# Key rows of an attention layer split into high and low parts before the transpose, by ScalarE and GpSimd

**Trace summary.** How to read it: one execution, slowest core, us unless ns; L and a number is a source line. 1 busy time by engine, 2 the same in 40 slices (tenths; PEclk the granted TensorE clock), 3 DMA queues, 4 the chain that set the end, 5 groups by cost and what they waited for, 6 DMA issues and landing times.

```text
span 2811.4 us, 42849 instructions
## 1 busy us (share of the span) xinstructions
PE 2725.0 (97%) x14784; PEld 2373.5 (84%) x14784; DVE 1898.9 (68%) x2726; ACT 1501.2 (53%) x2987; POOL 1077.1 (38%) x956
## 2 busy tenths in 40 slices
PE   7999999999999999979999989999999999999999
PEld 7998989989898999967887778888888888888887
DVE  6777787777778787775776666555555555666655
ACT  5666666666666666654454434444444444344443
POOL 5633334243333424331000444444443444444443
PEclk9999999999999999989999999999999999999999
DMA  8742424243242423224455986666667976666663
GB/s 267 265 138 91 156 96 160 92 145 112 97 150 96 150 96 133 92 90 144 168 173 193 357 330 239 236 236 266 265 242 283 350 286 234 232 235 238 237 237 131
DMA packets 181808, 544.09 MB, mean 194 GB/s; under 512 B 14736, under 2 KB 88208, under 8 KB 136592
## 3 DMA queue, kind: packets, MB, share of 16 engines
q1 hardware_dynamic: 180016, 541.25, 52.8%
q10 hardware_dynamic: 1632, 0.79, 0.1%
HBM read 470.81 MB, written 71.17 MB: 193 GB/s over the span
## 4 chain that ended last, share of the span: by engine, by line
PE 81%; issue 7%; DVE 5%; ACT 3%; DMA 3%; POOL 1%; SPq 1%; ACTq 0%; POOLq 0%; DVEq 0%
PE banks L2159 21%; PE banks L2135 21%; PE banks L417 17%; PE banks L662 5%; PE banks L559 4%; PE banks L561 4%; PE banks L634 3%; PE banks L821 2%; PE banks L664 2%; PE banks L509 2%; DVE mx L578 1%; ACT p_all L601 1%; ACT pt_hi L643 1%; DVE p_all L623 1%; DMA u_factors<-y_stage 1%
## 5 line engine op out<-in xcount | busy, mean ns | idle before, releaser
L2135 PE MATMUL banks<-u,w 128*128 128x512 f32 x2688 | 614.6, 390 | 3.0 <-issue 2.3
L417 PE MATMUL banks<-w_hi,u_ring 128*128 128x384 f32 x2048 | 589.9, 348 | 10.9 <-DVE u_ring L1311 4.3
L2135 PEld LDWEIGHTS banks<-u,w 128*128 128x128 f32 x2688 | 505.4, 188 | 109.2 <-issue 3.3
L2159 PE MATMUL banks<-w,a_hi 128*128 128x512 f32 x1792 | 553.6, 390 | 7.1 <-DVE y L2057 7.1
L1900 POOL TENSOR_TENSOR w<-w_raw,w 128x1024 fp32r<-128x1024 f32 x96 | 246.2, 2578 | 559.5 <-DVE a_lo L2038 281.6
L601 ACT ACTIVATE p_all<-banks,bias 128x1024 f32<-128x1024 f32 (+7 forms) x384 | 331.6, 866 | 182.7 <-DVE bias L581 116.2
L2159 PEld LDWEIGHTS banks<-w,a_hi 128*128 128x128 f32 x1792 | 337.4, 188 | 77.6 <-issue 7.4
L417 PEld LDWEIGHTS banks<-w_hi,u_ring 128*128 128x128 f32 x2048 | 376.4, 189 | 15.6 <-issue 9.7
L2159 PE MATMUL banks<-w,a_lo 128*128 128x512 f32 x896 | 349.4, 390 | 0.0
L447 POOL TENSOR_TENSOR qk_rs<-qk_var,minus_half 128x4 f32<-128x4 f32 x128 | 129.4, 1011 | 564.3 <-DVE qk_var L441 564.3
L417 PE MATMUL banks<-w_lo,u_ring 128*128 128x384 f32 x1024 | 344.9, 337 | 0.0
(11 more groups left out here) (151 smaller groups left out, 4730.5 us busy)
## 6 DMA issues: line engine op xcount, KB each, us to landing
u<-u_factors SPq DMA_DIRECT2D x224, 1024.0 KB, 9.5
u_ring<-u_scratch SPq DMA_DIRECT2D x112, 1024.0 KB, 5.2
w_raw<-in_mlp_w SPq DMA_DIRECT2D x128, 512.0 KB, 6.7
u_scratch<-u_ring SPq DMA_DIRECT2D x16, 1024.0 KB, 5.0
u_factors<-q_hi SPq DMA_DIRECT2D x23, 512.0 KB, 4.4
u_factors<-q_lo SPq DMA_DIRECT2D x23, 512.0 KB, 4.5
w_raw<-in_a_w_in SPq DMA_DIRECT2D x90, 128.0 KB, 4.6
p_all<-in_x SPq DMA_DIRECT2D x16, 512.0 KB, 5.9
```

Of the source, the lines that this page charges most:

```text
L417: last = pe.matmul(proj[:, 0:3 * HD], u[:, part, kt, :], w[:, kt, :], start=(kt == 0 and part == 0 and w is w_hi), stop=(kt == KT - 1 and ...
L2135: last = pe.matmul(banks[:, UP_BANKS[p] + f, :], w[:, 2 * k2 + k, f * P:(f + 1) * P], u[:, :, part, k, :], start=(STARTS[p] and k2 == 0 an ...
L2159: last = pe.matmul(banks[:, DOWN_BANKS[p] + t, :], a[:, p % 2, f, t * P:(t + 1) * P], b[:, f, :], start=(STARTS[p] and f == 0 and a is a_h ...
```

**Starting point.**

| what | before |
|---|---|
| time, median of 3 runs | 2813.56 us (2813.12 to 2814.98) |
| the profiled execution: time, span | 2813.21 us, 2811.4 us |
| busy over the span: TensorE, VectorE, ScalarE, GpSimd | 97%, 68%, 53%, 38% |
| 400 to 700 us: TensorE, VectorE, ScalarE, GpSimd busy | 293.44, 229.20, 199.60, 115.03 us of 300 |
| 700 to 1000 us: TensorE busy | 293.60 us of 300 |
| 1500 to 2811 us (MLP): TensorE busy | 1289.68 us of 1311 |
| granted TensorE clock, mean | 0.992 |
| 10 to 1260 us, TensorE waiting for `o_sum` of VectorE (L682) | 9.2 us in 7 waits |
| the same, for `pt_lo` of VectorE (L649) | 7.5 us in 3 waits |
| the same, for `p_all` of ScalarE (L601) | 6.5 us in 7 waits |
| the same, for `p_all` of VectorE (L623) | 3.2 us in 2 waits |

**Task.**

```python
def rms_norm(x, g):
    y = x * lax.rsqrt(jnp.mean(x * x, axis=-1, keepdims=True) + EPS)
    return y * g

def diff_attention(h, w_in, q_g, k_g, ...):          # h: 1 x 2048 x 1024, float32
    q, k, v = jnp.split(h @ w_in, 3, axis=-1)
    q = rms_norm(q.reshape(B, S, 8, 2, 64), q_g)     # 8 heads, 2 maps, 64 wide
    k = rms_norm(k.reshape(B, S, 8, 2, 64), k_g)
    v = v.reshape(B, S, 8, 128)
    # for each block of 128 queries, chunk-causal:
    s = jnp.einsum('bqhmd,bshmd->bhmqs', qi, k) * 64 ** -0.5
    p = jax.nn.softmax(jnp.where(mask, s, -jnp.inf), axis=-1)
    pd = p[:, :, 0] - lam * p[:, :, 1]
    return jnp.einsum('bhqs,bshe->bqhe', pd, v)
# layer: x + rms_norm(diff_attention(...)) @ w_out, then a squared-ReLU MLP
# (1024 -> 4096 -> 1024) with its own norm and residual
```

**Modification.** The product of the norm is parted: GpSimd writes the queries twice as before, and the keys once into a new tile `k_row`. At the head of ScalarE's next step it rounds `k_row` into the high half of the keys in `qk_nat`; GpSimd then subtracts, and writes the low half beside it. TensorE turns high and low together, and waits for the low half. The turned keys go to `k_s` with one copy by ScalarE, and VectorE's subtraction for the keys is gone.

```diff
+    k_row = sb("k_row", [P, 2, DH])
     def act_keep_qkv(act, n):
         if n >= 2:
-            act.wait_ge(qk_normed, n - 1)
+            act.wait_ge(k_normed, n - 1)
     def pool_norm_qk(pool, n):
         pool.wait_ge(qk_rs_set, n + 1)
         if n:
             pool.wait_ge(qk_turned, n)
         pool.tensor_tensor(
-            qk_nat[:, :, :, :],
-            qkv[:, n % 2, 0:2 * HD].rearrange("p (g d) -> p g d", g=4).unsqueeze(2)
-            .to_broadcast([P, 4, 2, DH]),
-            qk_rs[:, :].unsqueeze(2).unsqueeze(3).to_broadcast([P, 4, 2, DH]),
+            qk_nat[:, 0:2, :, :],
+            qkv[:, n % 2, 0:HD].rearrange("p (g d) -> p g d", g=2).unsqueeze(2)
+            .to_broadcast([P, 2, 2, DH]),
+            qk_rs[:, 0:2].unsqueeze(2).unsqueeze(3).to_broadcast([P, 2, 2, DH]),
             ALU.mult).then_inc(qk_normed, 1)
+        if n:
+            pool.wait_ge(k_row_lo_set, n)
+        pool.tensor_tensor(
+            k_row[:, :, :], qkv[:, n % 2, HD:2 * HD].rearrange("p (g d) -> p g d", g=2),
+            qk_rs[:, 2:4].unsqueeze(2).to_broadcast([P, 2, DH]), ALU.mult).then_inc(k_normed, 1)
+
+    def act_high_k(act, n):
+        act.wait_ge(k_normed, n + 1)
+        if n:
+            act.wait_ge(qk_turned, n)
+        act.activation(qk_nat[:, 2:4, 0, :].bitcast(F32R), k_row[:, :, :], ACT.Copy).then_inc(k_row_hi_set, 1)
+
+    def pool_low_k(pool, n):
+        pool.wait_ge(k_row_hi_set, n + 1)
+        pool.tensor_tensor(qk_nat[:, 2:4, 1, :], k_row[:, :, :], qk_nat[:, 2:4, 0, :], ALU.subtract)\
+            .then_inc(k_row_lo_set, 1)
     def pe_turn_qk(pe, n):
         pe.wait_ge(qk_normed, n + 1)
+        pe.wait_ge(k_row_lo_set, n + 1)
     def dve_turned_qk(dve, n):
         dve.scalar_tensor_tensor(q_lo[:, :, rows], turned(slot, 0), g_q[:, :],
                                  q_hi[:, :, rows].bitcast(F32), ALU.mult, ALU.subtract)\
            .then_inc(q_lo_set, 1)
-        dve.tensor_tensor(k[low, :, rows], turned(slot, 1, low), k[low, :, rows].bitcast(F32), ALU.subtract)\
-           .then_inc(k_lo_set, 1)
         # gpsimd: prologue, small_step and big_step, first thing
+            if n - 1 < ALL:
+                pool_low_k(pool, n - 1)
         # scalar: first_step, small_step and big_step, first thing
+            if n - 1 < ALL:
+                act_high_k(act, n - 1)
```

More of the change, by code:

```diff
@@ L339, in attention_engines @@
         sem("v_hi_set"), sem("v_lo_set"), sem("qk_normed"), sem("qk_turned"))
-    q_hi_set, k_hi_set, q_lo_set, k_lo_set = (
-        sem("q_hi_set"), sem("k_hi_set"), sem("q_lo_set"), sem("k_lo_set"))
+    k_normed, k_row_hi_set, k_row_lo_set = sem("k_normed"), sem("k_row_hi_set"), sem("k_row_lo_set")
+    q_hi_set, k_set, q_lo_set = sem("q_hi_set"), sem("k_set"), sem("q_lo_set")
     scored, piece_max, bias_set, exp_done = (
@@ L445, in pool_factor_qk @@
         if n:
-            pool.wait_ge(qk_normed, n)
+            pool.wait_ge(k_normed, n)
         pool.tensor_tensor(qk_rs[:, :], qk_var[:, :], minus_half[:, :], ALU.pow).then_inc(qk_rs_set, 1)
@@ L490, in wait_slot @@
         else:
-            pe.wait_ge(k_lo_set, last[1] + 1)
+            pe.wait_ge(q_lo_set, last[1] + 1)
     def wait_rows_used(pe, t, n):
@@ L525, in act_turned_qk @@
         act.activation(q_hi[:, :, rows], turned(slot, 0), ACT.Copy, scale=g_q[:, :]).then_inc(q_hi_set, 1)
-        act.activation(k_s[hp % 2][:, :, rows], turned(slot, 1), ACT.Copy).then_inc(k_hi_set, 1)
+        act.activation(k_s[hp % 2][:, :, rows], turned(slot, 1), ACT.Copy).then_inc(k_set, 1)
     def dve_turned_qk(dve, n):
         hp, j = split(n)
-        slot, rows, low = slot_of("qk", n), slice(j * P, (j + 1) * P), slice(DH, P)
-        k = k_s[hp % 2]
-        dve.wait_ge(k_hi_set, n + 1)
+        slot, rows = slot_of("qk", n), slice(j * P, (j + 1) * P)
+        dve.wait_ge(k_set, n + 1)
         dve.scalar_tensor_tensor(q_lo[:, :, rows], turned(slot, 0), g_q[:, :],
@@ L545, in pe_scores @@
                 pe.wait_ge(u_lo_set, NT)
-            pe.wait_ge(k_lo_set, a + 1)
+            pe.wait_ge(k_set, a + 1)
             pe.wait_ge(q_lo_set, a + 1)
@@ L905, in act_keep_u2 @@
         if t == 0 and n == 0:
-            act.wait_ge(qk_normed, ALL)
+            act.wait_ge(k_normed, ALL)
             act.wait_ge(v_lo_set, ALL)
@@ L1086, in gpsimd @@
                 low_weights(pool, 1, 0)
+            if j:
+                pool_low_k(pool, j - 1)
             pool_factor_qk(pool, j)
@@ L1165, in scalar @@
                 high_u(j + 1)
+            if j:
+                act_high_k(act, j - 1)
             if j == 0:
```

**Effect.** The edit cost 1.4% of the run time.

The changed kernel takes 2856.55 us (median of 4 runs, 2854.22 to 2858.84) against 2814.02 us for the kernel before: a ratio of 1.0143, 95% interval 1.013 to 1.0155, 42.5 us slower. Its profiled execution has a span of 2856.8 us, against 2811.4 us.

A forecast was written before the change was run, and what follows sets the result against it. TensorE, busy 293.44 of 300 us, was taken as the bound where the change acts. 8 us for big steps, plus 2 at head ends, less 2 in prologue and small steps: 2813.6 + 8 = 2821.5 us, range 2807 to 2841.

The forecast's parts named there:

- The lateness in a big step: Big steps on ScalarE and VectorE: late keys start the exponential and `o_sum` 0.7 to 0.8 us late.
- the big steps' term: 56 big steps: chain 0.3 us longer each, TensorE's slack takes half or more, leaving 56 x 0.15, 8 us slower.
- 2 us at the ends of heads: Ends of heads: some 2 us added to the time.
- 2 us won in the prologue and the small steps: Prologue and small steps: 2 us less, since VectorE's relief from its subtraction counts there.
- The way to the other side: Head ends: TensorE's 19.9 us of waits on VectorE shrink, big steps absorb the late rounding; near 2807 us.

**Why the prediction was wrong.**

The measured time is 2856.6 us, the forecast was 2821 us with a range from 2807 to 2841 us. It was right that the kernel gets slower, and by late exponentials; the size was wrong. The main cause of the 42.5 us: at the head of each step ScalarE, which works in order, waits for key rows that GpSimd has only just made (185.5 us in 125 waits from 10 to 1260 us), and holds back the exponentials and `o_tmp` that VectorE, and then TensorE, need. That wait and a copy put alone into the kernel before made it 2868.0 us against 2816.2 us. With TensorE's wait for the low half taken out and ScalarE's left, the changed kernel still took 2852.4 us; with both taken out (GpSimd rounding in ScalarE's place) it took 2807.8 us, so the work added on GpSimd costs nothing by itself. In these two kernels TensorE turned the queries twice, in place of queries and keys, so their scores are wrong. Taking out ScalarE's wait alone does not help (2870.5 us): VectorE's combination then comes earlier and runs into GpSimd's subtraction for the low half (1.57 us where it is 0.46), and TensorE waits for that 48.7 us in all.

- **The lateness in a big step: the mechanism was right, the size holds for another step.** The forecast worked out, for step 13 of a head (steps 0 to 15, the big ones from 8), that the exponential and `o_sum` start 0.7 to 0.8 us late, because the keys come at the end of a GpSimd chain of about 2.2 us. That step's exponential started 2.14 us behind the power in the kernel before (707.59 to 709.73) and starts 2.56 us behind it in the changed one, 0.42 us late; `o_sum` is 0.66 us late. Changed kernel, step 13:

```profile
733.95 1.01 POOL L448 TENSOR_TENSOR qk_rs<-qk_var,minus_half 128x4 f32<-128x4 f32 x1 [6.02 <-DVE qk_var L442]
...
735.61 0.40 POOL L462 TENSOR_TENSOR k_row<-rows,qk_rs 128x128 f32<-128x128 f32 x1
...
736.51 1.11 ACT L616 ACTIVATE p_all<-banks,bias 128x1024 f32<-128x1024 f32 x1
```

  The keys are written 2.06 us behind the start of the power, `o_tmp` starts 0.22 us behind the copy and the exponential 0.25 us behind `o_tmp`, where the forecast had added some 0.37 us each time. In the smaller steps the lateness is larger: 0.95, 0.82 and 0.70 us in steps 9 to 11, since the exponential had started earlier there and now starts 2.56 us behind the power in all. That this comes near the forecast's 0.7 to 0.8 us is luck. The sizes of the operations were about right: 0.61, 0.40 and 0.46 us on GpSimd, forecast as 0.65, 0.46 and 0.46, and 0.31 us on ScalarE, forecast as 0.37.

- **The step that failed first: the big steps' term, 56 steps at 0.15 us.** It was made of a lateness less the 0.43 us that VectorE wins back, and half of the rest was to vanish in TensorE's slack. Measured between TensorE's turns, the steps from 7 to 15 cost 22.6 us in seven heads, 0.46 us for each of 49 steps, where the forecast allowed 8 us. The exponentials of steps 9 to 15 are 0.55 us late in the mean, so nearly all of the lateness came through, and what VectorE wins back hardly counted: with both waits gone these steps gained 4.1 us in all, 0.08 us each, net of what GpSimd's added work takes from VectorE. And the big step that was read is one of the roomy ones, step 13: the power starts at 707.59 and TensorE turns at 710.87, 3.28 us later. In step 10 of the same trace of the kernel before it is 2.29 us:

```profile
673.27 1.01 POOL L447 TENSOR_TENSOR qk_rs<-qk_var,minus_half 128x4 f32<-128x4 f32 x1 [5.54 <-DVE qk_var L441]
674.36 1.04 POOL L453 TENSOR_TENSOR qk_nat<-rows,qk_rs 128x512 f32<-128x512 f32 x1
...
675.01 1.11 ACT L601 ACTIVATE p_all<-banks,bias 128x1024 f32<-128x1024 f32 x1 [1.06 <-DVE bias L581]
...
675.56 0.60 PE L509 MATMUL banks<-ident,qk_nat 128*128 128x128 f32 x4
```

  The rows were ready at 675.40 and turned at 675.56. A path that needs 3.04 us from the power to the turn (709.26 to 712.30 in the changed kernel, and the same in all of steps 9 to 12) has 0.24 us to spare in the one step and lacks 0.75 us in the other. And the cost falls from 1.18 us between the turns of steps 9 and 10 to 0.24 and 0.17 us between those of steps 12, 13 and 14. TensorE's turn is only one of the two edges, and the lateness of the exponentials falls in the same way: without TensorE's wait these steps still cost 21.9 us.

- **The step that failed next: 2 us at the ends of heads.** They cost 13.2 us. About 1 us in each of six, 5.9 us in all, comes without the help of the clock. The sum held GpSimd's durations fixed, but the product of the norm starts there during VectorE's combination and is stretched, 2.26 us where 0.61 is usual. The kernel before shows this already, with 2.69 us for a product of 1.04 us. The other 7.4 us go with four stretches at half clock (granted clock 0.50), for which nothing in the forecast stood. With the rounding moved behind the exponentials in the first step of each head alone, the head ends cost 3.3 us and the kernel took 2846.7 us.

- **The step with the wrong sign: 2 us won in the prologue and the small steps.** The prologue costs 7.4 us, the small steps nothing. Of the 7.4 us, 2.9 us come in one block, where GpSimd splits a weight tile ahead of the subtraction and TensorE waits 2.76 us. In most other blocks GpSimd's 128-element product falls into VectorE's norm of the input (two SBUF inputs) and takes 1.38 us in place of 0.40; then come ScalarE's copy, the value rows and the subtraction, and TensorE waits 0.56 us:

```profile
64.56 1.63 DVE L1335 SCALAR_TENSOR_TENSOR p_all<-p_all,x_rs 128x1024 f32<-128x1024 f32 x1 [1.45 <-POOL x_rs L1091]
65.07 1.38 POOL L462 TENSOR_TENSOR k_row<-rows,qk_rs 128x128 f32<-128x128 f32 x1
...
66.87 0.46 POOL L474 TENSOR_TENSOR qk_nat<-k_row,qk_nat 128x128 f32<-128x128 f32 x1
...
67.43 0.63 PE L527 MATMUL banks<-ident,qk_nat 128*128 128x128 f32 x4 [0.56 <-issue]
```

  This part is TensorE's new wait: with it alone taken away the prologue cost 0.4 us, and the whole kernel was only 4.1 us faster.

- **The way to the other side: the number was met, not by that way.** The forecast priced a time near 2807 us if TensorE's waits on VectorE at the ends of heads shrink and the big steps absorb the late rounding. With the waits in place nothing was absorbed. Without them the kernel took 2807.8 us, but TensorE's waits at the ends of heads did not shrink: from 10 to 1300 us those for `o_sum` went from 9.2 to 9.0 us, those for `pt_lo` from 10.9 to 11.2 us, and the head ends cost 1.0 us more. The gain lay in the prologue (3.7 us) and the big steps (4.1 us). That the numbers agree is luck.

What is not settled: how much of the 42.5 us is ScalarE's and how much TensorE's has no single answer, since each hides the other (2852.4 us with ScalarE's wait alone, 2870.5 us with TensorE's alone, 2856.6 us with both). In the changed kernel as it stands the head ends follow ScalarE's wait (9.9 of 13.2 us went when it was moved back in the step), the prologue follows TensorE's, and in steps 9 to 12 either wait alone costs as much or more. ScalarE's wait and its copy of 0.31 us were not parted in every step either; at the head ends, with the copy kept and moved behind the exponentials, 0.35 us was left of about 1 us. That 7.4 us go with the half clock is read from the rows. That the longer pauses cause them is not shown: a kernel without ScalarE's wait had two such stretches at head ends with TensorE's idle time at 2.4 us, as in the kernel before, and the one in which the subtraction was then moved ahead of the value rows had none with 3.0 us.

**What to carry to other kernels.**

One wait and one small copy a step cost 52 us when put alone into the kernel before. They stood at the head of an in-order engine's step with an operand that comes out of the same step's longest chain. Before an operation is moved, take the time at which its operand is ready, and ask what stands behind it on the new engine. Where the loop has steps of growing size, read the slack in the tightest of them (here the turn came 2.29 us behind the power, against 3.28 us in the one that was read). And count, for every new GpSimd operation, which VectorE operation it falls beside.

**What the runs showed of the hardware.**

- GpSimd operations of 0.40 to 0.61 us took 1.38 to 2.26 us when they started inside a VectorE operation with two SBUF inputs, and ended 0.3 to 0.5 us behind it. Started 0.03 us ahead of the VectorE operation, the same subtraction took 0.45 us, and VectorE's took 1.77 us in place of 1.55. Moving the one subtraction ahead of the value rows, by 0.23 us, took a kernel from 2870.5 to 2841.4 us; some 10 us of that go with stretches at half clock, six between 22 and 1250 us in the first and none in the second.
- Stretches at half clock came at some head ends and not at others of the same kernel, with the same pattern of work around them: at four of the first six in the changed kernel (TensorE idle 3.2 us there), and in the other kernels at four (3.2 us), two (3.3), none (3.0), one (2.6), two (2.4) and none (2.4, and none in the kernel before). Each went with 1.4 to 2.7 us more, where the head end without one cost about 1 us in the changed kernel.
